# Low parts of the activation blocks in the down projection: three of seven per chunk computed on GpSimd

**Profile.** How to read it: one execution, slowest core, us unless ns; L and a number is a source line. 1 busy time by engine, 2 the same in 40 slices (tenths; PEclk the granted TensorE clock), 3 DMA queues, 4 the chain that set the end, 5 groups by cost and what they waited for, 6 DMA issues and landing times.

```text
span 3193.3 us, 56235 instructions
## 1 busy us (share of the span) xinstructions
PE 2954.0 (93%) x23081; PEld 2794.3 (88%) x23081; DVE 2336.9 (73%) x3603; ACT 1369.8 (43%) x2349; POOL 272.4 (9%) x246
## 2 busy tenths in 40 slices
PE   7989999969998768998997999999999999999995
PEld 7979999968776557887996899999999999999995
DVE  6647787856585443775658888888888888888887
ACT  5434555536454322443224444444444444444342
POOL 0000000024431100111431000000000000000010
PEclk9989999989899978999998999999999999999997
DMA  7654444368341661335334343444443446534332
GB/s 206 204 151 122 113 118 117 105 210 274 137 159 74 261 207 36 103 83 163 86 91 159 104 124 114 118 131 131 131 118 117 129 141 218 167 108 148 101 115 109
DMA packets 520143, 439.30 MB, mean 138 GB/s; under 512 B 35138, under 2 KB 475665, under 8 KB 513013
## 3 DMA queue, kind: packets, MB, share of 16 engines
q1 hardware_dynamic: 458128, 306.94, 33.2%
q0 software_dynamic: 17488, 75.78, 6.3%
q10 hardware_dynamic: 44272, 52.98, 4.9%
HBM read 377.43 MB, written 66.55 MB: 139 GB/s over the span
## 4 chain that ended last, share of the span: by engine, by line
PE 46%; DVE 5%; DMA 1%; issue 1%; ACT 1%; DVEq 0%; ACTq 0%; SPq 0%
PE i L3017 39%; PE i L131 6%; DVE x_blocks L3521 1%; DVE f_half L3483 1%; DMA x_blocks<-s_blk 1%; DVE y_rows L3593 0%; DVE ln_parts L3527 0%; DVE y_rows L3598 0%; DVE resid L3382 0%; DMA x_rows<-s_h 0%; DVE x_blocks L3396 0%; DVE h_rows L3516 0%; ACT x_blocks L3298 0%; PE i L3026 0%; DVE f_sum L3465 0%
## 5 line engine op out<-in xcount | busy, mean ns | idle before, releaser
L3017 PE MATMUL i<-x_blocks,f_half 128*128 128x272 f32 x10752 | 1364.9, 289 | 36.1 <-DVE h_rows L3516 14.1
L3017 PEld LDWEIGHTS i<-x_blocks,f_half 128*128 128x128 f32 x10752 | 1355.9, 190 | 41.0 <-DVE x_blocks L3521 17.1
L571 PE MATMUL a<-xb_in,w_half 128*128 128x272 f32 x4200 | 549.4, 293 | 14.1 <-DVE w_half L939 12.1
L571 PEld LDWEIGHTS a<-xb_in,w_half 128*128 128x128 f32 x4200 | 539.0, 191 | 23.0 <-issue 10.8
L3232 ACT CAST f_half<-w_ring 128x1024 fp32r<-128x1024 f32 (+2 forms) x370 | 346.3, 936 | 402.7 <-PE i L3017 342.4
L3483 DVE TENSOR_TENSOR f_half<-w_ring,f_half 128x1024 fp32r<-128x1024 f32 (+2 forms) x362 | 393.5, 1087 | 80.7 <-ACT f_half L3232 78.2
L939 DVE TENSOR_TENSOR w_half<-w_ring,w_half 128x1024 fp32r<-128x1024 f32 x129 | 157.6, 1222 | 85.8 <-ACT w_half L709 85.5
L3483 DVE TENSOR_TENSOR f_half<-f_sum,f_half 128x1024 fp32r<-128x1024 f32 (+2 forms) x148 | 159.6, 1078 | 80.4 <-ACT f_half L3232 80.4
L3232 ACT CAST f_half<-f_sum 128x1024 fp32r<-128x1024 f32 (+2 forms) x148 | 138.7, 937 | 153.5 <-PE i L3017 153.5
L709 ACT CAST w_half<-w_ring 128x1024 fp32r<-128x1024 f32 x125 | 131.3, 1050 | 107.7 <-PE a L571 104.6
L2989 POOL TENSOR_TENSOR f_half<-w_ring,f_half 128x512 fp32r<-128x512 f32 x8 | 11.9, 1492 | 1405.7 <-ACT f_half L3232 1405.7
(11 more groups left out here) (532 smaller groups left out, 4450.8 us busy)
## 6 DMA issues: line engine op xcount, KB each, us to landing
w_ring<-in_ffn_w_up_dram SPq DMA_DIRECT2D x88, 1024.0 KB, 6.0
w_ring<-in_w_in_dram SPq DMA_DIRECT2D x52, 1024.0 KB, 8.7
w_ring<-in_ffn_w_down_dram SPq DMA_DIRECT2D x24, 1536.0 KB, 7.3
w_ring<-in_w_o_dram SPq DMA_DIRECT2D x16, 1024.0 KB, 6.2
x_blocks<-s_blk ACTq DMA_DIRECT2D x17, 816.0 KB, 5.1
s_proj<-st ACTq DMA_DIRECT2D x48, 272.0 KB, 2.4
s_blk<-x_sums ACTq DMA_DIRECT2D x22, 544.0 KB, 6.7
kv_ring<-in_cmp_w_dram SPq DMA_DIRECT2D x16, 512.0 KB, 8.3
```

Source lines behind the costliest of these rows:

```text
L571: last = nc.tensor.matmul(ps[bank][:, 0:HT2], half(q, w)[:, k], XB[v[j]][:, k], start=j in (0, 1, 3) and k == 0 and i == 0, stop=k == HK - ...
L3017: last = nc.tensor.matmul(ps[bank][:, 0:HT2], half(e, j, wl_)[:, s], XB[:, x0 + s, xl_, BLK_OF[j]], start=start and s == 0 and i == 0, sto ...
```

**Old kernel.**

- median of 3 runs: 3199.98 us (3199.47 to 3203.7)
- the profiled execution, own time: 3195.08 us
- the profiled execution, span: 3193.3 us
- TensorE busy: 2954.0 us (93%)
- VectorE busy: 2336.9 us (73%)
- ScalarE busy: 1369.8 us (43%)
- GpSimd busy: 272.4 us (9%)
- granted TensorE clock, mean: 0.961
- down projection, first to last block load by ScalarE's queue: 2628.3 to 3055.4 us

**Reference program.**

```python
def conv_ffn(x, buf, w_up, conv_w, w_down):
    u, v = jnp.split(x @ w_up, 2, axis=-1)
    uc, new_buf = causal_dwconv(u, buf, conv_w)
    return (jax.nn.gelu(uc) * v) @ w_down, new_buf
...
    f, fbuf = conv_ffn(h, ffn_buf, ffn_w_up, ffn_conv_w, ffn_w_down)
    y = layer_norm(DN_ALPHA * h + f, ln2_g, ln2_b)
```

**Patch.** Blocks 2, 3 and 4 of each chunk get their low parts from GpSimd, through the semaphore `lp`, which GpSimd's weight parts of the last chunk already use and whose counts now start at 12. The other four blocks stay on VectorE. Every wait for a block's low part goes through `block_low_wait`, which picks the semaphore and its count.

```diff
-        LOW_N, n_low = {}, [0, 0]
+        LOW_N, n_low = {}, [0, 12]
...
+        X_POOL = (2, 3, 4)
+        XQ_N, n_xq = {}, [0, 0]
+        for c in range(4):
+            for b in range(7):
+                n_xq[b in X_POOL] += 1
+                XQ_N[c, b] = n_xq[b in X_POOL]
...
+            def block_low_wait(eng, c, b):
+                eng.wait_ge(lp if b in X_POOL else xq, XQ_N[c, b])
...
-                            sp.wait_ge(xq, 7 * c + b + 1)
+                            block_low_wait(sp, c, b)
...
-                sp.wait_ge(xq, 28)
+                block_low_wait(sp, 3, 6)
+                block_low_wait(sp, 3, 4)
...
+                def block_low(c, b):
+                    gp.wait_ge(xhq, 7 * c + b + 1)
+                    nc.gpsimd.tensor_tensor(block_of(c, b, 1), raw_block(c, b), block_of(c, b, 0).bitcast(F32), ALU.subtract).then_inc(lp, 1)
+
+                for c in range(4):
+                    for b in X_POOL:
+                        block_low(c, b)
...
                         if first:
-                            pe.wait_ge(xq, 7 * c + j + 1)
+                            block_low_wait(pe, c, j)
...
                         for xc_, b in X_PREP.get((e, n), ()):
-                            x_low(xc_, b)
+                            if b not in X_POOL:
+                                x_low(xc_, b)
```

**Effect.** New time over old: 1.0040, so close to no change.

| | before | after |
|---|---|---|
| median of 7 runs | 3198.87 us (3196.23 to 3203.7) | 3212.67 us (3208.12 to 3218.31) |
| ratio after / before | | 1.0040, 95% interval 1.0030 to 1.0051 |
| profiled execution, span | 3193.3 us | 3212.1 us |
| VectorE busy in it | 2336.9 us, 3603 instructions | 2353.1 us, 3591 instructions |

The kernel became 0.4% slower, 13.8 us by the medians. VectorE executes twelve instructions fewer and is busy 16.2 us longer.

What follows compares the result with a forecast made beforehand. The prediction took VectorE's in-order queue as the bound at each change of chunk. TensorE losing some 1.8 us more at each of four changes gave about 7 us: 3200 + 7 = 3207 us, 8 times in 10 between 3195 and 3220.

Steps and rivals of the forecast that it cites:

- A VectorE operation stands still for the whole GpSimd one: During GpSimd subtractions: a VectorE operation on two SBUF operands waits throughout, 3.76 us per moved part instead of occupying 1.86.
- The price on VectorE: Over four chunk changes: 20.5 us of low parts removed, 41.4 us of GpSimd operations blocking, net 20.9 us, partly absorbed by slack.
- about 1.8 us lost by TensorE per change of chunk, four times alike: Second chunk change: row addition near 2792 instead of 2790.17, TensorE losing some 1.8 us more; four such changes, about 7 us.
- The other side, 3191 us: Down projection: little stands still, about half of TensorE's 17.3 us of waits goes; faster by over 0.2% given 0.15.
- the prediction's first premise: At each chunk change VectorE's in-order queue is the bound; at the second, three 1.86 us low parts delay the row addition.

**Why the prediction was right on the mechanism and short on the size.**

**The main cause.** GpSimd's twelve subtractions hold VectorE's operations on two SBUF operands while they run. With the twelve low parts left out the kernel took 3197.44 us; with the same subtractions put back on GpSimd into unused space, where no product waits for them, it took 3211.97 us; the changed kernel takes 3212.67 us. The 14.5 us between the first two are the price of the subtractions, as much as the 13.8 us by which the change is slower than the kernel before. Nearly all of it is the hold: up to 1.9 us, by the trace of that run, can be a wait of TensorE for another of GpSimd's results, a weight low part of the last chunk that now runs behind the subtractions.

**Forecast and outcome.** The prediction was 3207 us, within 3195 to 3220, with a chance of 0.50 for slower by over 0.2%; 3212.67 us was measured. The direction and the reason held; the increase was put at 7 us and is 13.8.

**A VectorE operation stands still for the whole GpSimd one.** This had been read from a single pair of rows of the kernel before, an operation of 0.7 us that lasted 4.79 us beside a GpSimd one of 4.72 us. It held: beside the moved low parts operations of 0.95 us last 4.08 to 4.40 us. Beside GpSimd fills, which read nothing, the same operations last 0.95 us, and a row addition with one operand in PSUM takes its 0.43 us even beside a subtraction. The Trainium skill, page "SBUF — State Buffer", section "Who interferes with whom", states that a VectorE instruction with two SBUF inputs contends with a GpSimd instruction that reads SBUF, not with one that only writes it; its section "Summary: rules for kernel authors" adds that the second one to issue is blocked until the first finishes. The runs here agree: 4.08 to 4.40 us beside subtractions, 0.95 us beside fills.

**The price on VectorE.** The prediction put 20.5 us of removed work against 41.4 us of holding, a net 20.9 us. Measured by busy time: leaving the low parts out took VectorE from 2336.9 to 2319.3 us, 17.6 us; in the changed kernel it was busy 2353.1 us, so 33.8 us of holding and a net 16.2 us. That is somewhat less than the estimate, although GpSimd's twelve operations lasted 46.6 us and not 41.4. A row addition ran beside one of them unharmed; what else made up the difference was not measured.

**The step that failed: about 1.8 us lost by TensorE per change of chunk, four times alike.** The prediction walked through the second change, got 1.8 us, and multiplied by four. In the profiled executions the changed kernel fell behind by a further 5.3, 0.8, 2.5 and 4.2 us at the four changes, 12.8 us in all, and regained 1.5 us after them. The walk named the weight halves' low parts as held, but followed only what that does to the row addition, and expected it near 2792 instead of 2790.17. In the after trace it stands at 2807.44, which without the 12.77 us by which that trace already ran late is 2794.67, 4.5 us later and not 1.8. Two things were missed. VectorE's order there has a weight low part that TensorE needs at once, ahead of the row addition: TensorE waited 4.95 us for it, and 13.2 us over the down projection for such parts. And at the first change an earlier block, still on VectorE, was itself held (5.30 instead of 1.85 us) and kept an addition from TensorE for 5.5 us. On the other side the second change gave back 3.7 of its 4.5 us. About half of that is waiting that the kernel before has right behind, for the activation blocks 5 and 6: 2.70 us there, 0.81 us after the change. Most of the rest is its first 36 products behind the row addition: they took 6.26 us after a wait of 3.43 us, at a granted clock of 0.59 in the first 4 us, while in the changed kernel they took 4.72 us. So the 0.8 us of this change is no sign that the estimate of 1.8 was close.

**The other side, 3191 us.** The prediction's rival assumed that little would stand still and that half of TensorE's 17.3 us of waits for row additions and blocks would go. (Counted in full, with the row additions of the first chunk, these waits were 18.2 us.) The condition failed, but so did the price: with the twelve low parts left out, so that nothing was held and nothing subtracted, the kernel was not measurably faster than before (ratio 0.9995, interval 0.9982 to 1.0007). That leaves room for a gain of at most 5.8 us; the profiled execution's down projection was 3.5 us shorter, and with fills in place of the subtractions 3.0 us. So the prediction's first premise, that VectorE's queue is the bound at each change of chunk, holds only as far as the next wait in line. Most of the waiting moved there: at the second change TensorE then waited 5.94 us behind a block whose transfer ScalarE awaited for 6.08 us. Three waits of that kernel stand behind the same block of their chunk and add up to 11.2 us; in two of them ScalarE had waited for the transfer.

**What stays open.** The two profiled executions differ by 18.8 us, the medians by 13.8. Of the 18.8 us, 11.3 lie in the down projection; the other 7.46 lie ahead of the change, where both kernels do the same work, and how much of that is chance was not settled. Nor was it tested whether a GpSimd operation that reads one operand holds VectorE as the subtraction does.

**What to carry to other kernels.**

An idle engine is not free capacity if its operations hold those of the busy one: ask of a move from VectorE to GpSimd how long the new instruction holds VectorE's two-operand work, and compare that with what the old one occupied (here 33.8 us against 17.6 us). Look in the trace of the kernel before for one VectorE operation that overlaps a GpSimd one; its length shows the price per operation, and what VectorE owes TensorE within that time can become a wait. Before paying for relief, leave the work out altogether and time it: here even that gained nothing that the medians show, since most of the waiting moved to what was next in line.

**What the runs showed of the hardware.**

VectorE and GpSimd took turns: at the second change GpSimd ran three subtractions in 12.66 us, and VectorE's held operations lasted 4.15, 4.40 and 4.08 us, about one subtraction each. GpSimd is held as well: the first two subtractions at the first change took 9.17 us together, the third, which began first and had VectorE waiting, 3.74 us. After TensorE's wait of 4.95 us at the second change its granted clock was 0.50, the 1.2 GHz level, and its next 18 products took 4.42 us; the 36 products after them took 4.72 us at a granted clock of 1.00.
